# One DMA for two neighbouring slots of a weight ring in a decoder layer on eight cores

**Profile.** One profiled execution on the slowest core, in us unless ns is written; L12 is line 12 of the kernel. 1 busy time (PEld: TensorE's weight loads), 2 busy tenths in 40 slices (PEclk: granted clock), 3 DMA queues, 4 the chain that ended last, 5 costly groups with the idle time before them and its releaser, 6 DMA issues.

```text
span 737.6 us, 6110 instructions; the slowest of 8 cores (728.8 to 737.6 us)
## 1 busy us (share of the span) xinstructions
PE 466.1 (63%) x2429; PEld 219.0 (30%) x2429; DVE 346.5 (47%) x541; ACT 96.7 (13%) x228; POOL 95.5 (13%) x119
## 2 busy tenths in 40 slices
PE   0519449978967675655457586546585776556765
PEld 0417337756522221222015211101142223213211
DVE  0765467365553360842614630202976653253354
ACT  2100010101200000001112100101021232212222
POOL 1000000000000000000000000000034454343310
PEclk9858859987997897888558787768687898888976
DMA  8999999999999999999999999999999999999991
GB/s 269 338 336 338 340 333 346 341 342 345 339 347 339 339 346 338 338 341 342 344 344 336 324 319 343 330 341 332 342 334 323 344 338 333 330 325 330 341 320 76
DMA packets 25674, 242.35 MB, mean 329 GB/s; under 512 B 5467, under 2 KB 6235, under 8 KB 6363
## 3 DMA queue, kind: packets, MB, share of 16 engines
q0 software_dynamic: 16560, 144.29, 56.7%
q1 hardware_dynamic: 8496, 97.22, 40.0%
q10 hardware_dynamic: 590, 0.45, 0.2%
HBM read 260.59 MB, written 0.26 MB: 354 GB/s over the span
## 4 chain that ended last, share of the span: by engine, by line
DMA 70%; PE 16%; DVE 9%; issue 2%; another core or an unknown queue 2%; ACT 2%; POOL 0%; DVEq 0%; POOLq 0%
DMA ring<-w_ada 19%; DMA wring<-w_p 17%; DMA v_rows<-v_experts,idx_v 9%; DMA wring<-w_pq 6%; DMA wring<-w_out 6%; DMA wring<-w_uk 5%; DMA u_rows<-u_experts,idx_m 4%; DMA wring<-w_gate 3%; DVE acc L1028 2%; PE ps L489 2%; DVE u_rows L1308 2%; PE ps L476 2%; PE ps L650 2%; PE ps L838 1%
## 5 line engine op out<-in xcount | busy, mean ns | idle before, releaser
L1028 DVE SCALAR_TENSOR_TENSOR acc<-ring,small,acc 128x1024 f32<-128x1024 f32 (+1 forms) x105 | 182.8, 1741 | 96.8 <-DMA ring<-w_ada 93.7
L489 PE MATMUL ps<-wring,hT 128*128 128x512 f32 x128 | 78.0, 766 | 52.8 <-DMA wring<-w_p 52.0
L1308 DVE SCALAR_TENSOR_TENSOR u_rows<-u_rows,ps 128x1024 f32<-128x1024 f32 x64 | 75.1, 1218 | 36.9 <-PE ps L766 21.4
L389 POOL DMA_DIRECT2D ring<-w_ada x40 | 21.3, 535 | 344.5 <-DVE acc L1028 343.7
L476 PE MATMUL ps<-hT,wring 128*128 128x256 f32 x256 | 60.5, 390 | 0.0
L489 PEld LDWEIGHTS ps<-wring,hT 128*128 128x128 f32 x128 | 30.0, 246 | 100.6 <-DMA wring<-w_p 63.2
L838 PE MATMUL ps<-v_rows,mixw 128*32 128x512 f32 x256 | 40.7, 705 | 26.6 <-DMA v_rows<-v_experts,idx_v 24.0
L395 POOL DMA_INDIRECT u_rows<-u_experts,idx x32 | 31.7, 992 | 186.5 <-DVE idx_v L1234 133.1
L476 PEld LDWEIGHTS ps<-hT,wring 128*128 128x128 f32 x256 | 48.1, 193 | 13.0 <-issue 7.0
L766 PE MATMUL ps<-hbw,sel 96*128 96x512 bf16 x128 | 41.1, 435 | 8.7 <-DVE u_rows L1308 7.4
L471 PE MATMUL ps<-hT,wring 128*128 128x256 f32 x128 | 35.9, 430 | 16.9 <-ACT hT L872 16.9
(11 more groups left out here) (291 smaller groups left out, 437.4 us busy)
## 6 DMA issues: line engine op xcount, KB each, us to landing
ring<-w_ada POOLq DMA_DIRECT2D x40, 2048.0 KB, 32.9
wring<-w_p SPq DMA_DIRECT2D x16, 1408.0 KB, 30.5
wring<-w_out SPq DMA_DIRECT2D x8, 2048.0 KB, 21.3
wring<-w_pq SPq DMA_DIRECT2D x8, 2048.0 KB, 21.5
wring<-w_gate SPq DMA_DIRECT2D x7, 2048.0 KB, 23.6
wring<-w_p SPq DMA_DIRECT2D x8, 1600.0 KB, 26.4
wring<-w_uq SPq DMA_DIRECT2D x3, 1536.0 KB, 36.6
hT<-x_all SPq DMA_DIRECT2D x1, 2048.0 KB, 13.5
```

The costliest lines, as they stand in the source:

```text
L389: pool.dma_start(ring[:, n % RING, :], src).then_inc(ada_full[n % RING], 16)
L489: mm(ps[:, n, :], hT[:, k, t * P:(t + 1) * P], w_tile(m)[:, c * 512:(c + 1) * 512], start=k == 0, stop=k == KD - 1)
L1028: ins = stt(a, src, cs[:, k:k + 1], a, ALU.mult, ALU.add)
L1308: stt(half, half, 1.0, flat(ps[:, 1 + 2 * hf:3 + 2 * hf, :]), ALU.mult, ALU.mult, accum_out=dots[:, i, hf:hf + 1]).then_inc(u_dot, 1)
```

**Old kernel.**

| | before |
|---|---|
| median of 3 runs | 744.26 us (742.9 to 744.94) |
| span of the profiled execution, slowest core | 737.6 us |
| spans of the eight cores | 728.8 to 737.6 us |
| DMA packets, bytes, mean rate | 25674, 242.35 MB, 329 GB/s |
| SyncE's queue (q1): packets, MB, share of 16 engines | 8496, 97.22, 40.0% |
| GpSimd's queue (q0): packets, MB, share of 16 engines | 16560, 144.29, 56.7% |
| PE busy, VectorE busy | 466.1 us (63%), 346.5 us (47%) |
| DMA in the chain that ended last | 70% |

**Computes.**

```python
mod = (silu(c) @ w_ada + b_ada).reshape(B, 6, 1, D_MODEL)        # shift1 scale1 gate1 shift2 scale2 gate2
h = rmsnorm(x, g_pre_mix) * (1.0 + scale1) + shift1
proj = h @ w_in
q_lat, kv_lat, k_rope, mq, mk, mv = split(proj)
o = concat([rmsnorm(mla_group(q_lat, kv_lat, k_rope, w_uq, w_ukv)), rmsnorm(moba_group(mq, mk, mv))])
x = x + gate1 * rmsnorm(o @ w_out)
h2 = rmsnorm(x, g_pre_ffn) * (1.0 + scale2) + shift2
q = h2 @ w_peer_q                                   # scores against sub_keys_1, sub_keys_2; top 16 of each, top 16 of the sums
a = gelu(einsum('cd,ckd->ck', h2, u_experts[ids])) * g
x = x + gate2 * rmsnorm(einsum('ck,ckd->cd', a, v_experts[ids]))
```

**Modification.** Two neighbouring slots of the weight ring, and the two tiles in them, become one pair with one DMA, one semaphore and one input tensor in DRAM, in which the rows of the two tiles lie behind each other. A row is then 22.5 KB (two p2 tiles), 25.6 KB (p1) or 32 KB (out, pq, gate2). The pair j is asked for when both tiles of pair j - 2 have been consumed; 53 tiles give 27 pairs, the last of one tile. TensorE still reports each tile as consumed. The pairs follow the order of the stream: (uq2, uk), (uv, out0), (out7, pq0) and (pq7, sub-keys) are each one. GpSimd's ring and its DMAs stay as they are; its one gate2 tile is now a part of the same input tensor.

```diff
+PAIRS = [sum(w for _, _, w in TILES[m:m + 2]) for m in range(0, len(TILES), 2)]
...
-        w_full = [sem(f"w_full{q}") for q in range(WRING)]
+        w_full = [sem(f"w_full{q}") for q in range(WRING // 2)]
...
         def w_tile(m):
-            return wring[:, m % WRING, :]
+
+            pair, at_ = m // 2 % (WRING // 2), m % 2 * TILES[m // 2 * 2][2]
+            return wring[:, 2 * pair:2 * pair + 2, :].rearrange("p s c -> p (s c)")[:, at_:at_ + TILES[m][2]]
...
-            for m, (name, i, width) in enumerate(TILES):
-                if m >= WRING:
-                    sp.wait_ge(w_used, m - WRING + 1)
-                i += G2_RING if name == "gate2" else 0
-                sp.dma_start(w_tile(m)[:, 0:width], args[f"w_{name}"][i]).then_inc(w_full[m % WRING], 16)
+            for j in range(len(PAIRS)):
+                if 2 * j >= WRING:
+                    sp.wait_ge(w_used, 2 * j - WRING + 2)
+                pair = j % (WRING // 2)
+                dst = wring[:, 2 * pair:2 * pair + 2, :].rearrange("p s c -> p (s c)")[:, 0:PAIRS[j]]
+                sp.dma_start(dst, args[f"w{j}"]).then_inc(w_full[pair], 16)
...
             def w_wait(m):
-                pe.wait_ge(w_full[m % WRING], 16 * (m // WRING + 1))
+                pe.wait_ge(w_full[m // 2 % (WRING // 2)], 16 * (m // WRING + 1))
```

More of the change, by code:

```diff
@@ L387, in _ @@
                     pool.wait_ge(ada_used, ada_done(n - RING))
-                src = args["w_ada"][n] if n < ADA_TILES else args["w_gate2"][n - ADA_TILES]
-                pool.dma_start(ring[:, n % RING, :], src).then_inc(ada_full[n % RING], 16)
+                pool.dma_start(ring[:, n % RING, :], args["w_ada"][n]).then_inc(ada_full[n % RING], 16)
             def gather(table, n, own, multi, row, full):
@@ L1412 @@
     }
+    streams = {name: shared.pop(f"w_{name}") for name, _, _ in STREAM}
+    shared["w_ada"] = np.concatenate([shared["w_ada"], streams["gate2"][:G2_RING]], 0)
+    for j in range(len(PAIRS)):
+        shared[f"w{j}"] = np.concatenate([streams[name][i + (G2_RING if name == "gate2" else 0)]
+                                          for name, i, _ in TILES[2 * j:2 * j + 2]], 1)
     maps = []
```

**Estimate beforehand.** The prediction took the kernel to be bound by its DMA transfers. Its terms, 3.5 + 1.5 + 3 + 2 - 2 = 8 us of loss, of which it kept 6, gave 750 us, range 739 to 763.

**Outcome.** The kernel now needs 1.2% more time.

The changed kernel takes 753.41 us (4 runs, 752.47 to 757.11), the kernel before 744.31 us (4 runs, 742.9 to 744.94): a ratio of 1.0125, 95% interval 1.0084 to 1.0166. The change makes it 9.1 us slower. In the profiled executions the span of the slowest core goes from 737.6 to 751.8 us.

The account below looks back on a forecast made before the run.

Parts of the forecast that it names:

- The main cause: Weight ring: three tiles in flight before, just one other pair afterwards; its 4.19 MB last 12.6 us at 332 GB/s.
- The rate hardly follows the row size, so longer rows gain little: Weight transfers: rows of 22 to 32 KB were expected to give nothing to about 2 us over the whole span.
- In the steady query product, where nothing lies between two tiles, the queue stays fed: Steady query product: two tiles take about 6.8 us, the pair in flight lasts 12.6 us, so the queue stays fed.
- The hole at the norms: Last output and first query tile share a pair: 13.9 us from landing to next request, about 3.5 us idle DMA.
- The sums in mid-stream: Output product: the mid-stream sums for the norms cost perhaps 1 or 2 us more, entered as 1.5 us.
- The sub-keys that land with the last query tile: On the way to the routing: the last query tile lands only with the 1 MB of sub-keys behind it, about 3 us.
- Coarser steps of the gate tiles: Gate tiles after the sub-keys: they come in coarser steps, a loss of about 2 us.
- The 4 us taken off the sum: Whole span: 2 us off for rate, then 8 us cut to 6 as neighbouring transfers fill part of the loss.

Follow-up runs that it names:

- second execution: The changed kernel run once more without further edits, against the kernel before on the same chip: 744.53 us against 736.23 us, ratio 1.0109.
- the first changed run: The changed kernel as first measured, pairs throughout the weight ring, against the kernel before: 753.41 us against 744.31 us, ratio 1.0125.

**Why the prediction held, and which of its terms did not.**

The prediction was a loss of 6 us, to 750 us, because a ring that holds two pairs has only one in flight while the other is consumed; measured was 753.41 us, a loss of 9.1 us.

**The main cause stands and is shown.** Two tiles that land together and are asked for together leave the DMA engines without work whenever the time from their landing to the end of the second tile is longer than what is still in flight. With each tile landing by itself from the first tile behind the second projection (uq) on, asked for at the same count of consumed tiles, the kernel took 736.49 us where the changed one took 744.53 us and the kernel before 736.23 us on the same chip; idle time of the DMA engines between 410 and 490 us fell from 8.7 to 1.7 us. That the rows are also shorter there is not the reason: with short rows in every pair and joint landing the idle time in that stretch was 7.7 us. With pairs only from uq on the ratio to the kernel before was 1.015, with pairs only ahead of it 0.995.

**The rate hardly follows the row size, so longer rows gain little: held.** The second projection streams at 341 GB/s with rows of 11 KB and of 22.5 KB alike. The profile reads 354 GB/s from HBM over the span before and 347 after. The Trainium skill, "DMA: Bandwidth & Descriptors", section "Specifications", puts the limit of HBM for one core at about 358 GB/s; the 354 GB/s agree with a kernel near that limit.

**In the steady query product, where nothing lies between two tiles, the queue stays fed: held.** From 490 to 545 us the DMA share of the changed kernel is 1.00.

**The hole at the norms, forecast 3.5 us (3.3 by the forecast's own figures): 5.9 us.** The last output tile and the first query tile are one pair, with the norms between them. On the slowest core the request came 14.9 us after the landing (forecast 13.9), its bytes 1.9 us later (forecast 2), and the pair in flight was through about 10 us after the landing, not 12.6. The forecast counted that pair's full 4.19 MB from the landing of the one before; but at 338 GB/s from 465 to 475 us, with nothing else in flight there and next to nothing after, only 3.4 MB were left to move. Over the eight cores the hole is 4.5 us on average.

**The sums in mid-stream, forecast 1.5 us: 5.1 us.** This is the term that failed most. The 24 small matmuls for the norms (5.3 us) stand between the two tiles of one pair, so on the slowest core the request came 12.2 us after the landing, not 6.8 us, and the pair in flight was through after some 8 us; the DMA engines stood still for half of 445 to 455 us. The clock has a part in this size. Before this pair TensorE waits 12 to 15 us for the landing, and its granted clock there falls to 0.50, the lower level (1.2 GHz). Where the clock is still 0.50 during the sums, they take 5.3 us and the DMA engines are idle 4.3 to 6.6 us in the 14 us from their start; where it is 0.90 to 1.00, near the upper level (2.4 GHz), they take 2.8 to 3.1 us and the idle time is 1.1 to 3.4 us. Eight cores of the two executions of the changed kernel are of the one kind and eight of the other. In the kernel before, where tiles land singly, the same sums took 2.8 or 2.9 us on seven of the eight cores. That the clock is the cause of the larger holes is read from these sixteen traces and was not tested by a run of its own.

**The sub-keys that land with the last query tile, forecast 3 us: no idle time of their own.** TensorE waits 4.0 us for the joint landing, but from 490 to 545 us the DMA engines are busy 1.00 of the time. A wait of an engine that is not the bottleneck was priced as if it were on the path.

**Coarser steps of the gate tiles, forecast 2 us: about 1 us.** From 540 to 560 us, where TensorE works on gate tiles and the routing in turn, the idle time is 1.3 us in the changed kernel (1.7 us in its second execution) and 0.3 us in the kernel before. That the gate pairs are its cause is read from its place alone.

**The 4 us taken off the sum: nothing of them came.** The forecast took off 2 us for a higher rate and 2 us because neighbouring transfers would fill part of the holes. The rate stayed, and the idle time of the whole span rose by 8.0 us on the mean of the cores (18.9 to 26.9 us): idle time in mid-kernel adds to the end. In the expert gathers, from 140 us to 20 us before the end, it is 0.5 us before and 0.8 us after, so nothing is made up there. That the forecast of 6 us lies as near to 9.1 us as it does is in part luck, as both holes came out larger and the 3 us of the sub-keys did not come.

**Not foreseen: the order of the two streams shifts.** With the long rows the second projection takes about 122 us in every kernel (125 in the first changed run) and about 145 us in every kernel with rows of 11 KB; with the long rows TensorE then waits 40 to 44 us for the modulation, where it waited 2.5 us before. This large wait costs nothing: with pairs only up to there the kernel took 732.25 us against 735.50 us. The stream as a whole is what bounds this part, and the bytes come in another order. What gives the 0.5% there was not settled.

**What to carry to other kernels.**

Before merging two transfers of a ring, write down for every pair the time from its landing to the end of its second tile, chains and side work between the tiles included, and compare it with what is still in flight; with half the ring landing at once some 8 to 10 us of transfers were left here, and two places, with 12.2 and 14.9 us, exceeded it. Count on the lower clock there: after 12 to 15 us of waiting for a pair TensorE began it at a granted clock of 0.50. When larger transfers are wanted for other reasons, let each slot report its own landing. A wait of 44 us that the trace newly shows is no cost while the DMA engines stay busy through it; the stretch's DMA share says which wait to look at.

**What the runs showed of the hardware.**

In this kernel the size of a row changes how two queues share the DMA engines. With 22.5 KB rows on the weight queue against 16 KB rows on the modulation queue the 23 MB of the second projection came in about 122 us, with 11 KB rows in about 145 us, at one total rate (340 to 344 GB/s, means of the cores). Where the requests were made in pairs with the short rows it took 145.6 us too, some 7 us of which the DMA engines stood idle; so most of the difference, though not shown to be all, goes with the rows. The Trainium skill, "DMA: Bandwidth & Descriptors", section "Queues, rings and completion order", says that each DMA engine goes round the queues that have work and drains a whole packet before it switches. The traces agree in direction: the weight queue's packets fell from 8496 to 4752 for the same bytes, and its part of the stream grew.
